# A two-layer hybrid decoder: weights kept as bf16 copies in DRAM by one tile of each layer

### What does this kernel compute?

```python
for i in range(DEPTH):                          # DEPTH = 2, D_MODEL = 1024, SEQ = 2048, D_FF = 2816
    h = rmsnorm(x, norm_mix_gain[i])
    z = h @ w_in[i]                             # 1024 x 3072
    a_u, a_gate, b_q, b_f, b_v, b_g, c_b, c_c, c_v = jnp.split(z, PROJ_SPLITS, axis=-1)
    y_a = rglru_group(a_u, a_gate, ...)
    y_b = hgrn2_group(b_q, b_f, b_v, b_g, ...)
    y_c = shortconv_group(c_b, c_c, c_v, ...)
    y = jnp.concatenate([y_a, y_b, y_c], axis=-1)
    x = x + y @ w_out[i]                        # 1024 x 1024
    x = x + conv_ffn(rmsnorm(x, norm_ffn_gain[i]), ffn_w_up[i], ffn_conv_w[i], ffn_w_down[i])
    gate = jax.nn.sigmoid(x @ ple_w_gate[i])    # 1024 x 1024
    x = x + gate * (p[i] @ ple_w_proj[i])       # 256 x 1024
return rmsnorm(x, final_norm_gain)
```

### Which lines change?

In each layer the first tile (for the input projection's groups the second) stores every weight group, once it has landed in its slot, to a new DRAM tensor in bf16; SyncE issues these stores, and a slot is loaded again only when its store too has ended. Later tiles of the layer load from the copy instead of the f32 weights. The 22 groups of the up projection (numbers 16 to 37) are loaded in f32 by every tile as before. SyncE's loads of x and stores of the result now stand in one program with the stores of weights, in the order of the steps.

```diff
+def copier(t, g):
+    return None if 16 <= g < 38 else t - t % NT + (1 if g < 12 else 0)
+def copied(t, g):
+    return copier(t, g) == t
+def from_copy(t, g):
+    return copier(t, g) is not None and t > copier(t, g)
...
+    w_b_d = nc.dram_tensor("w_bf16", [DEPTH, 128 * GOFF[-1]], BF16).ap()
...
+    s_wst = [sem(f"w{i}_kept") for i in range(NW)]
+    s_wpk = sem("wpp_kept")
...
+    def kept(qi):
+        return sum(copied(*STREAM[q]) for q in range(qi % NW, qi + 1, NW))
+    def w_rows(src, l, g):
+        return src[l][128 * GOFF[g]:128 * GOFF[g + 1]].rearrange("(p n) -> p n", p=128)
...
             if j == 16 and t > 0:
                 e.wait_ge(s_fg, FGI[t - 1, "PP", KC - 1])
+                if (t - 1) % NT == 0:
+                    e.wait_ge(s_wpk, 16 * ((t - 1) // NT + 1))
...
             if qi >= NW:
                 e.wait_ge(*w_read(qi - NW))
-            src = w_d[l][128 * GOFF[g]:128 * GOFF[g + 1]].rearrange("(p n) -> p n", p=128)
-            e.dma_start(out=wbf[sl][:, 0:n], in_=src).then_inc(s_wld[sl], 16)
+                if copied(*STREAM[qi - NW]):
+                    e.wait_ge(s_wst[sl], 16 * kept(qi - NW))
+            src = w_d
+            if from_copy(t, g):
+                q0, src = QI[copier(t, g), g], w_b_d
+                e.wait_ge(s_wst[q0 % NW], 16 * kept(q0))
+            e.dma_start(out=wbf[sl][:, 0:n], in_=w_rows(src, l, g)).then_inc(s_wld[sl], 16)
...
-            e.dma_start(out=wpp, in_=w_d[l][128 * GOFF[G_PP]:128 * GOFF[G_PP + 1]].rearrange(
-                "(p n) -> p n", p=128)).then_inc(s_pT, 16)
+            if t % NT > 0:
+                e.wait_ge(s_wpk, 16 * (l + 1))
+            e.dma_start(out=wpp, in_=w_rows(w_d if t % NT == 0 else w_b_d, l, G_PP)).then_inc(s_pT, 16)
...
+        def keep(qi):
+            t, g = STREAM[qi]
+            sl = qi % NW
+            e.wait_ge(s_wld[sl], 16 * (qi // NW + 1))
+            e.dma_start(out=w_rows(w_b_d, t // NT, g), in_=wbf[sl][:, 0:GN[g]]).then_inc(s_wst[sl], 16)
+        def PP(t, n):
+            if t % NT == 0 and n == 0:
+                e.wait_ge(s_pT, 32 * (t + 1))
+                e.dma_start(out=w_rows(w_b_d, t // NT, G_PP), in_=wpp).then_inc(s_wpk, 16)
...
+        steps = {"PP": PP, "MH": MH, "ZX": ZX}
+        for kind, t, s in ORDER:
+            for g in weights_of(kind, s):
+                if copied(t, g):
+                    keep(QI[t, g])
+            if kind in steps:
+                steps[kind](t, s)
```

More of the change, by code:

```diff
@@ L1104, in sp_program, with MH, ZX @@
         e.dma_start(out=rI[:, 0:384], in_=cst_d[:]).then_inc(s_const, 16)
[L1105 to L1109, removed]
+        def keep(qi):
[7 more added lines that the diff above has]
+                e.dma_start(out=w_rows(w_b_d, t // NT, G_PP), in_=wpp).then_inc(s_wpk, 16)
+        def MH(t, s):
+            i = t + 1
+            if i < NT:
+                e.wait_ge(s_hyM, 8 * i)
+                e.dma_start(out=x_res[:, :, TT * i:TT * i + TT],
+                            in_=x_d[:, TT * i:TT * i + TT].rearrange("(k p) t -> p k t", p=128)).then_inc(s_xin[i], 16)
+        def ZX(i, s):
             for k in range(KC):
```

### Where does the old version spend its time?

One profiled execution on the slowest core, in us unless ns is written; L12 is line 12 of the kernel. 1 busy time (PEld: TensorE's weight loads), 2 busy tenths in 40 slices (PEclk: granted clock), 3 DMA queues, 4 the chain that ended last, 5 costly groups with the idle time before them and its releaser, 6 DMA issues.

```text
span 1782.4 us, 27174 instructions; the slowest of 8 cores (1763.3 to 1782.4 us)
## 1 busy us (share of the span) xinstructions
PE 1659.9 (93%) x9008; PEld 770.9 (43%) x9008; DVE 1271.8 (71%) x2231; ACT 1063.2 (60%) x2021; POOL 260.9 (15%) x486
## 2 busy tenths in 40 slices
PE   5779999999999999999999999999999999799995
PEld 2333444444444444444444444444444444344441
DVE  3286698667966689576995679766886769768933
ACT  3656684557645576466755576555764666655723
POOL 1001111111111111111112111111111111111120
PEclk9879999999999999999999999999999999899997
DMA  9848998999869897699959998598976999888984
GB/s 184 136 83 116 149 141 139 152 153 160 135 94 156 143 160 117 111 158 148 147 92 159 159 154 136 99 153 146 162 114 113 157 151 144 176 132 140 140 152 99
DMA packets 79877, 247.93 MB, mean 139 GB/s; under 512 B 8448, under 2 KB 11136, under 8 KB 79744
## 3 DMA queue, kind: packets, MB, share of 16 engines
q0 software_dynamic: 70432, 229.01, 80.8%
q1 hardware_dynamic: 9312, 17.18, 3.4%
HBM read 466.76 MB, written 8.39 MB: 267 GB/s over the span
## 4 chain that ended last, share of the span: by engine, by line
PE 78%; DMA 8%; DVE 8%; ACT 3%; issue 2%; POOL 0%; SPq 0%; DVEq 0%; POOLq 0%; ACTq 0%
PE ps_accF L346 37%; PE ps_accM L346 23%; PE ps_po L346 19%; DMA sb_wbf<-w 8%; DVE sb_fbuf L804 2%; DVE sb_x_res L804 1%; DVE sb_hyM L804 1%; DVE sb_rU L804 1%; ACT sb_rs L551 1%; DVE sb_x_res L801 0%; DVE sb_Pm L801 0%; DMA sb_x_res<-x 0%; DVE sb_Sbf L801 0%; ACT L551 0%; ACT sb_rC L551 0%
## 5 line engine op out<-in xcount | busy, mean ns | idle before, releaser
L804 DVE SCALAR_TENSOR_TENSOR sb_fbuf<-sb_fbuf,sb_par 128x512 bf16<-128x512 bf16 x704 | 508.8, 749 | 86.9 <-ACT sb_fbuf L551 78.0
L1080 POOL DMA_DIRECT2D sb_wbf<-w x464 | 249.8, 540 | 1462.0 <-PE ps_accM L346 653.5
L346 PE MATMUL ps_accF<-sb_a_buf,sb_wbf 128*128 128x512 bf16 x1920 | 446.5, 388 | 11.1 <-DMA sb_wbf<-w 6.4
L346 PE MATMUL ps_accM<-sb_hyM,sb_wbf 128*128 128x512 bf16 x1344 | 323.4, 393 | 16.6 <-DMA sb_wbf<-w 9.0
L346 PE MATMUL ps_accF<-sb_hyF,sb_wbf 128*128 128x512 bf16 x1408 | 319.1, 380 | 0.3 <-DVE sb_x_res L801 0.3
L346 PE MATMUL ps_po<-sb_hyF,sb_wbf 128*128 128x512 bf16 x1408 | 318.2, 379 | 0.0
L346 PEld LDWEIGHTS ps_accF<-sb_a_buf,sb_wbf 128*128 128x128 bf16 x1920 | 189.4, 100 | 248.0 <-issue 37.3
L346 PEld LDWEIGHTS ps_accM<-sb_hyM,sb_wbf 128*128 128x128 bf16 x1344 | 132.8, 100 | 186.2 <-issue 41.9
L346 PEld LDWEIGHTS ps_accF<-sb_hyF,sb_wbf 128*128 128x128 bf16 x1408 | 137.6, 98 | 166.1 <-issue 2.3
L346 PEld LDWEIGHTS ps_po<-sb_hyF,sb_wbf 128*128 128x128 bf16 x1408 | 137.5, 98 | 164.4
L551 ACT ACTIVATE sb_fbuf<-ps_accF 128x512 bf16<-128x512 f32 x176 | 103.8, 594 | 104.9 <-PE ps_accF L346 104.4
(11 more groups left out here) (124 smaller groups left out, 1701.9 us busy)
## 6 DMA issues: line engine op xcount, KB each, us to landing
sb_wbf<-w POOLq DMA_DIRECT2D x336, 512.0 KB, 9.5
sb_wbf<-w POOLq DMA_DIRECT2D x128, 352.0 KB, 5.7
out<-sb_x_res SPq DMA_DIRECT2D x32, 256.0 KB, 3.8
sb_x_res<-x SPq DMA_DIRECT2D x3, 2048.0 KB, 17.1
sb_a_buf<-w POOLq DMA_DIRECT2D x8, 512.0 KB, 11.9
sb_x_res<-x SPq DMA_DIRECT2D x8, 256.0 KB, 6.6
sb_a_buf<-p POOLq DMA_DIRECT2D x8, 256.0 KB, 8.8
sb_wgt<-w_gates POOLq DMA_DIRECT2D x2, 192.0 KB, 11.3
```

Source lines behind the costliest of these rows:

```text
L346: return e.matmul(out, lhsT, rhs, start=start, stop=stop, skip_group_check=skip)
L804: return e.scalar_tensor_tensor(out=out, in0=in0, scalar=scalar, in1=in1, op0=op0, op1=op1)
L1080: e.dma_start(out=wbf[sl][:, 0:n], in_=src).then_inc(s_wld[sl], 16)
```

### How long did it take before?

| what | value |
| --- | --- |
| time, median of 3 runs | 1783.9 us (1782.2 to 1785.56) |
| the profiled execution's own time | 1783.43 us |
| its span on the slowest core | 1782.4 us |
| span of the 8 cores | 1763.3 to 1782.4 us |
| busy: TensorE, VectorE, ScalarE, GpSimd | 93%, 71%, 60%, 15% |
| weight loads through the slots | 336 of 512 KB, 9.5 us from issue to landing; 128 of 352 KB, 5.7 us |
| HBM read, written | 466.76 MB, 8.39 MB |

### Faster or slower?

Change in run time: -0.42%.

The changed kernel takes 1775.9 us (median), against 1783.9 us. The ratio is 0.9958, with a 95% interval of 0.994 to 0.9975. Some executions give the four cores of one die (cores 0 to 3, or 4 to 7) a lower clock and take longer; ratios, and times called undisturbed, leave these out. The profiled execution's span on its slowest core, core 1, is 1774.5 us (1763.6 to 1774.5 us over the eight cores); before it was 1782.4 us on core 5 (1763.3 to 1782.4 us).

What follows compares the result with a forecast made beforehand. TensorE was taken to set the pace, with transfers only just keeping up, so only its 18.2 us of waits for weights counted: -13 us won + 8 us lost to stores = -5 us, about 1779 us, 8 times in 10 between 1765 and 1797.

Steps and rivals of the forecast that it cites:

- faster loads can win no more than TensorE's waits for weights: Whole kernel: weights cost time only where TensorE waits for them, 18.2 us in 13 waits, about 1% of the span.
- the 243 us of load time: DMA engines: if copies move like the uncast queue, loads fall from 554 to 311 us of DMA time.
- The sums for the DMA engines: DMA engines, whole kernel: loads save 243 us of DMA time, stores add 119 us, 124 us less in all.
- 13 us of waits won in the tiles that only read: Tiles that don't copy: they lose most of their waits for weights, some 13 of 18.2 us.
- 8 us lost to stores: Copying tiles: per layer 2 us of stall for input groups' stores and 2 us for the down projection's, 8 us in all.
- the input groups among the up projection's steps: Copying tiles: four input groups there add about 4 x 1.85 us of stores on full DMA; 2 us stall per layer.
- The strongest way to the other side: Copying tiles: stores hold slots, loads come late through the up projection, some 10 us per layer; about 1799 us; slower 0.28.

### Why was the prediction right, and where its steps were not?

The prediction was 1779 us, faster by 5 us, between 1765 and 1797 us; the kernel takes 1775.9 us, faster by 8. The direction and the range held. Of its steps some held and some did not, and it was luck that gain and loss, both forecast at the wrong size and partly at the wrong place, summed to nearly the right number.

- **That faster loads can win no more than TensorE's waits for weights held as a bound, not as an account of the gain.** The prediction put these waits at 18.2 us, those of the slowest core (core 5). The slowest core after (core 1) waits 10.7 us, 7.5 us less, and its span is 7.9 us shorter; but these are two different cores. In the mean of the eight cores the waits fell by 1.65 us (11.6 to 9.95) and the span by 4.5. Part of the rest goes with the clock, which the prediction put at nothing: the 64 matmuls of the last tile's gate, without their idle time, took 18.0 us before and 17.2 us after (mean of eight). What is then left is not attributed. Of the 243 us of load time that the DMA engines were to save, nearly all stays off the path.
- **The sums for the DMA engines were right for the loads and too high for the stores.** The casting queue fell from 80.8% of 1782.4 us to 67.0% of 1774.5 us, that is from 1440 to 1189 us, 251 us less (243 forecast). The uncast queue rose from 61 to 144 us, 83 us more (119 forecast).
- **The sizes of gain and loss were wrong.** Forecast was 13 us of waits won in the tiles that only read, and 8 us lost to stores, 4 in each layer. Measured as the mean of the eight cores, the waits before the last tile's end did not fall at all: 6.1 us before, 7.6 us after. The tiles that only read did lose their waits (2.5 us between 480 and 900 us and 1.4 us between 1215 and 1690 us, both to 0.0), but between 900 and 1215 us, where the second layer stores, the waits rose from 1.1 to 5.9 us. The stores are the cause: when the second layer stored nothing and its tiles read the first layer's copies, the waits in this window were 0.0 us in the mean of cores 0 to 3 (5.8 us with the stores, and 4.6 us in a kernel that stores too, on the same chip). The first layer gave up only 0.6 us (0.2 at the start, 0.4 between 300 and 480 us).
- **The stores hit another place, and in another way, than forecast.** They were expected to slow the input groups among the up projection's steps. TensorE stays busy there (45.00 of 45 us between 990 and 1035 us). It waits a little earlier, in the output projection of the storing tile and before the fifth input group of the next one. On the slowest core after the change, TensorE (the last of these three waits, 3.0 to 4.5 us long, stands on all eight cores):

```profile
951.68 0.59 PE L370 MATMUL ps_accM<-sb_cb,sb_wbf 128*128 128x512 bf16 x2 [1.02 <-DMA sb_wbf<-w]
...
956.64 0.59 PE L370 MATMUL ps_accM<-sb_cb,sb_wbf 128*128 128x512 bf16 x2 [1.35 <-DMA sb_wbf<-w]
...
968.43 5.30 PE L370 MATMUL ps_accM<-sb_hyM,sb_wbf 128*128 128x512 bf16 x16 [3.00 <-DMA sb_wbf<-w]
```

and GpSimd:

```profile
943.65 0.53 POOL L1111 DMA_DIRECT2D sb_wbf<-w  x1 [8.61 <-DMA w_bf<-sb_wbf]
...
950.80 0.55 POOL L1111 DMA_DIRECT2D sb_wbf<-w  x1
...
968.40 1.07 POOL L1111 DMA_DIRECT2D sb_wbf<-w  x2 [7.75 <-DMA w_bf<-sb_wbf]
```

The load behind the common wait is the one at 950.80. Its slot held a group that is not stored, and it waited for no store; but it landed at 968.19, 17.4 us after its issue. In the mean of the eight cores this load took 17.0 us to land, before the change 13.2; TensorE's wait for it is 3.75 us in the mean (0.35 before). With no stores in the second layer it took 11.4 us, with all stores and no copy read 19.9. So most of what the stores cost here is that loads land later beside them. Slots held by a store cost less: the load of the fourth output group stands 8.61 us behind one, and on this core TensorE then waits 1.35 us for it; all waits in the output projection are 0.9 us in the mean of eight. The load at 968.40 stands 7.75 us behind a store, but no wait of TensorE follows from it. The Trainium skill says ("DMA: Bandwidth & Descriptors", section "Issuing engines are not separate DMA queues") that DMAs of whichever engine's queue end up on the same 16 DMA engines and interleave there. The trace agrees: f32 loads of 352 KB in the storing tile took 7.9 us, where the same loads took 5.9 us in the kernel before.
- **The main cause of the measured gain was not in the prediction: it is one wait near the end.** The prediction took the longest wait, 5.4 us, only as part of the sum of 18.2 us and did not look where it stands. In the last tile GpSimd issues the gate's remaining weights only after the load of p, which waits for the end of the down projection; TensorE then waits 3.3 to 8.1 us (eight cores) for them, and on the slowest core its granted clock was 0.50 in part of this stretch. With copies the loads land sooner and the wait is 0.6 to 3.7 us. The stretch from the last tile's MLP norm to the end went from 187.8 to 183.2 us (mean of eight cores), 4.6 us, and the span fell by 4.5 us; what the stretches before it won and lost cancels. From the slowest core before to the slowest after it went from 188.1 to 182.1 us, 6.0 of the 7.9 us by which the span fell.
- **Other runs agree.** On one slower chip, the last stretch took 185.0 and 185.5 us in two kernels that load the last tile's gate from copies, and 188.9 and 189.5 us in two that load it in f32 (means of cores 0 to 3). With only the last tile's gate and embedding projection copied, the slowest of cores 0 to 3 took 3.8 us less than before there; with all copies read but no stores in the second layer 9.3 us less. The difference is about what the second layer's stores take back in the full change (5.9 us in their stretch). With no copies at all, and only the gate's loads issued ahead of the load of p in the last tile, the wait is 0.0 us on all cores and the time is 0.9963 of the time before (0.9949 to 0.9977): 1773.37 us, beside 1773.29 us of the changed kernel on the same chip (undisturbed medians).
- **The strongest way to the other side, in which stores cost some 28 us (1799 us), had their price nearly right and the gain too low.** With all stores and no copy read the kernel took 1.0122 of the time before (1.0088 to 1.0156), some 22 us more. Since the full change is 8 us faster, reading the copies wins some 30 us beside those stores, where 13 were forecast; this is an estimate from the two ratios, taken on two chips.

What stays open: why the first layer's stores cost so little. GpSimd's loads wait for stores there as long (46.7 us up to 480 us, 45.3 us between 900 and 1215 us), but TensorE hardly does: 0.4 us before 300 us and 1.6 between 300 and 480 us (cores 0 to 3). That TensorE is less busy there anyway (31.7 of 45 us between 90 and 135 us), so that slots are used up more slowly, fits this, but no run tested it. Nor was it settled that copying the last tile's gate and embedding projection alone gives the whole gain: 3.8 us less (standard error 1.4) on one die of the slower chip is about the 4.6 us of the stretch, but the full change was not measured on that chip. That SyncE's loads of x and stores of the result now stand in one program with the stores of weights was not tried alone; from the gate's last matmul to the end, where the last results are stored, the kernel took 23.1 us before and 22.8 us after (mean of eight).

### What carries over to other kernels?

Look at where a wait stands before adding up all waits of a kind: one at the end, with no other work to fill it, counted in full here, and for more where the clock fell with it; the order of issue on one queue removed it at no cost. A load that waits for an early step of its own queue, like the one of p here, holds back all loads behind it. Before copies are kept, ask what their stores do to the loads beside them: up to the last tile's end, the waits won by the bytes saved in three tiles (3.9 us) did not pay here for the waits added in the tile that stores (4.8 us in the second layer), where a load of TensorE's next weights took 17.0 us to land instead of 13.2.

### What did the runs show of the hardware?

- Stores of bf16 to DRAM took less of the DMA engines' time than the mixed traffic on the uncast queue before led one to expect: 33.55 MB in 83 us more of that queue, 404 GB/s, against 283 GB/s before. This is an estimate that takes the queue's other traffic to have cost what it did before. Each store alone still took 10.2 us to land (median, 512 KB), longer than a copy's load (6.9 us).
- The copies' loads moved at about 290 GB/s, an estimate: 141 MB that are still cast take 886 us if they move at the 159 GB/s of before, which leaves 303 of 1189 us for 88 MB.
- Beside stores a load took longer to land though it waited for none of them: one f32 load of 512 KB took 13.2 us before, 17.0 us in the changed kernel, 19.9 us with all stores and no copy read, and 11.4 us without the stores of its layer (means of eight cores).
- The cores of one run wait for weights very differently, 7.3 to 18.2 us in the kernel before with the same program; the metric takes the slowest. A gain on that core (7.9 us) was larger than the mean of all (4.5 us).
- In and after a wait of TensorE of 5.41 us the granted clock was at the lower level (0.50, that is 1.2 GHz), also for the first of the matmuls after it; with one of 1.89 us it stayed at the upper level (1.00, 2.4 GHz). The 48 matmuls that followed took 12.39 and 10.52 us. The Trainium skill says ("TensorE: Matmul & The Clock Gate", section "What's actually happening") that the clock gate follows how busy the array has been, with half rate as its resting state; these rows agree.
